# Expert bias rows made once per expert, added by VectorE, and a SiLU in the expert gate

### What does this kernel compute?

```python
def expert_block(args):
    toks, e = args
    xb = h_pad[toks]
    gu = (xb @ w_gu[e]).astype(jnp.float32) + b_gu[e].astype(jnp.float32)
    x_glu = jnp.minimum(gu[:, :f], SWIGLU_LIMIT)
    x_lin = jnp.clip(gu[:, f:], -SWIGLU_LIMIT, SWIGLU_LIMIT)
    act = (x_glu * jax.nn.sigmoid(SWIGLU_ALPHA * x_glu) * (x_lin + 1.0)).astype(h.dtype)
    return act @ w_down[e] + b_down[e]
```

### Which lines change?

The bias matmuls leave the blocks. TensorE makes the bias rows of an expert once, in banks 6 and 7, between the gate-up and the down sweep of the expert before; ScalarE copies them to SBUF. VectorE, in place of ScalarE, takes the first half of each product out of PSUM and adds the bias in the same instruction. The gate is `Silu(1.702 x)`, with 1/1.702 put into the linear half; the sum of a block is split into its gate half and its linear half, and `scale_rows(1)` follows the activation. The selector is copied for the next expert as soon as the rows of the present one are made.

```diff
             # ScalarE
             act.wait_ge(s_fill, 16)
+            act.wait_ge(s_bias_full, 1)
+            nc.scalar.activation(bias_gu_now, bank[6][:], ACT.Copy).then_inc(s_bias_now[0], 1)
             with act.Fori(0, E) as e:
                 nb, bs = plan_of(act, e)
+                act.wait_ge(s_yac, bs + 1)
+                nc.scalar.activation(bias_down_now, bank[7][:, 0:QC], ACT.Copy).then_inc(s_bias_now[1], 1)
                 with act.Fori(0, nb) as i:
                     b = bs + i
-                    act.wait_ge(s_ga, b + 1)
-                    act.wait_ge(DVb.sem, 5 * b + 1)
-                    nc.scalar.activation(gu_first, bank[0][:], ACT.Copy).then_inc(s_gac, 1)
                     act.wait_ge(s_ystore, 64 * bs + 1)
                     keep(b + e + 1, i)
                     DVb.wait(act, b, "glu")
-                    nc.scalar.activation(sig, glu, ACT.Sigmoid, scale=1.702).then_inc(s_sig, 1)
+                    nc.scalar.activation(sig, glu, ACT.Silu, scale=1.702).then_inc(s_sig, 1)
+                act.wait_ge(s_bias_full, e + 2)
+                act.wait_ge(s_gac, bs + nb + 1)
+                nc.scalar.activation(bias_gu_now, bank[6][:], ACT.Copy).then_inc(s_bias_now[0], 1)
                 keep(bs + nb + e + 1, nb)
                 with act.Fori(0, nb) as i:
                     b = bs + i
-                    act.wait_ge(s_da, b + 2)
-                    nc.scalar.activation(y_first, bank[2][:, 0:QC], ACT.Copy).then_inc(s_yac, 1)
                     ...
             # VectorE
             with dve.Fori(0, E) as e:
                 nb, bs = plan_of(dve, e)
-                dve.wait_ge(s_d, bs + 1)
-                V.tensor_copy(pick_now[:], bc(pick[:, bass.ds(e, 1)], [3 * E, BLK])).then_inc(s_pick, 1)
+                dve.wait_ge(s_bias_full, e + 1)
+                V.tensor_copy(pick_now[:], bc(pick[:, bass.ds(e + 1, 1)], [3 * E, BLK])).then_inc(s_pick, 1)
                 with dve.Fori(0, nb) as i:
                     b = bs + i
+                    dve.wait_ge(s_bias_now[0], e + 1)
+                    dve.wait_ge(s_ga, b + 1)
+                    dve.wait_ge(DVb.sem, 6 * b + 1)
+                    V.tensor_tensor(gu_first, bank[0][:], bias_gu_now, ALU.add).then_inc(s_gac, 1)
                     dve.wait_ge(s_xt, b + 2)
                     scale_rows(0)
                     shift_rows(0, b + 1)
                     dve.wait_ge(s_gu, b + 1)
                     dve.wait_ge(s_gac, b + 2)
-                    DVb.done(V.tensor_tensor(gu_sum, gu_first, bank[1][:], ALU.add), "sum")
+                    DVb.done(V.tensor_tensor(glu, gu_first[:, 0:QC], bank[1][:, 0:QC], ALU.add), "sum")
                     DVb.wait(dve, b, "sum")
                     DVb.done(V.tensor_scalar(glu, glu, 7.0, None, ALU.min), "glu")
-                    DVb.done(V.tensor_scalar(lin, lin, 7.0, -7.0, ALU.min, ALU.max), "lin")
+                    DVb.done(V.tensor_tensor(lin, gu_first[:, QC:2 * QC], bank[1][:, QC:2 * QC], ALU.add), "sum2")
+                    DVb.wait(dve, b, "sum2")
+                    DVb.done(V.tensor_scalar(lin, lin, 7.0, -7.0, ALU.min, ALU.max), "clip")
+                    DVb.wait(dve, b, "clip")
+                    DVb.done(V.tensor_scalar(lin, lin, 1.0, 1.0 / 1.702, ALU.add, ALU.mult), "lin")
+                    DVb.wait(dve, b, "lin")
+                    dve.wait_ge(s_sig, b + 1)
+                    DVb.done(V.tensor_tensor(act_rows, lin, sig, ALU.mult), "act")
                     scale_rows(1)
-                    dve.wait_ge(s_sig, b + 1)
-                    DVb.done(V.tensor_tensor(sig, glu, sig, ALU.mult), "m")
                     shift_rows(1, b + 1)
-                    DVb.wait(dve, b, "m")
-                    DVb.done(V.scalar_tensor_tensor(act_rows, lin, 1.0, sig, ALU.add, ALU.mult), "act")
                 with dve.Fori(0, nb) as i:
                     b = bs + i
+                    dve.wait_ge(s_da, b + 2)
+                    dve.wait_ge(s_yc, b + 1)
+                    V.tensor_tensor(y_first, bank[2][:, 0:QC], bias_down_now, ALU.add).then_inc(s_yac, 1)
                     ...
             # TensorE
+            def bias_rows_of(n):
+                pe.wait_ge(s_pick, n + 1)
+                pe.wait_ge(s_bias_now[0], n)
+                pe.wait_ge(s_bias_now[1], n)
+                for j in range(4):
+                    mm(bank[6][j * BLK:(j + 1) * BLK, :], pick_now[:], bias_gu[:, :, j * QC:(j + 1) * QC], start=True, stop=True)
+                for j in range(4):
+                    ins = mm(bank[7][j * BLK:(j + 1) * BLK, 0:QC], pick_now[:], bias[:, 2 * FF + j * QC:2 * FF + (j + 1) * QC],
+                             start=True, stop=True)
+                ins.then_inc(s_bias_full, 1)
                     # gate-up sweep, behind the matmuls of a block
-                        pe.wait_ge(s_pick, e + 1)
-                        for j in range(4):
-                            ins = mm(bank[1][j * BLK:(j + 1) * BLK, :], pick_now[:], bias_gu[:, :, j * QC:(j + 1) * QC],
-                                     start=False, stop=True)
                         ins.then_inc(s_gu, 1)
 
-                    pe.wait_ge(DVb.sem, 5 * (bs + nb) + 1)
+                    bias_rows_of(e + 1)
+                    pe.wait_ge(DVb.sem, 6 * (bs + nb) + 1)
                     turn_act(bs + nb + e)
                     # down sweep, behind the matmuls of a block
-                        for j in range(4):
-                            ins = mm(bank[3][j * BLK:(j + 1) * BLK, 0:QC], pick_now[:], bias[:, 2 * FF + j * QC:2 * FF + (j + 1) * QC],
-                                     start=False, stop=True)
                         ins.then_inc(s_d, 1)
```

More of the change, by code:

```diff
@@ L149, in trunk @@
         bias = sb("bias", [3 * E, 3 * FF], BF16)
-        pick = sb("pick", [3 * E, E], BF16)
+        pick = sb("pick", [3 * E, E + 2], BF16)
         pick_now = sb("pick_now", [3 * E, BLK], BF16)
@@ L165, in trunk @@
         af = lambda a, n: a_front[:, a:a + n]
+        sqj = lvl[:].rearrange("p l i -> p (l i)")[:, 512:1536]
         diag = af(0, D).rearrange("p (k n) -> p k n", k=KT)
@@ L174, in trunk @@
         y_first = af(1536, QC)
+        bias_down_now = af(1792, QC)
+        bias_gu_now = sqj[:, 8:8 + 2 * QC]
         gu_sum = af(3072, 2 * QC)
@@ L211, in trunk @@
         tokid = tail[:, 384:388]
-        sqj = tail[:, 512:1536]
         wout = ring[:, 6 * SLOT:8 * SLOT].rearrange("p (h n) -> p h n", h=H)
@@ L381, in trunk @@
         s_yac = sem("first_half_rows_copied")
-        DVb = Signal(sem("block_vector"), ["sum", "glu", "lin", "m", "act"], before=1)
+        DVb = Signal(sem("block_vector"), ["sum", "glu", "sum2", "clip", "lin", "act"], before=1)
+        s_bias_full = sem("bias_tile_full")
+        s_bias_now = sems("bias_tile_copied", 2)
         DVx = Signal(sem("block_rows_ready"), ["am", "aa", "bm", "ba"])
@@ L545, in _ @@
                 rr = slice(r * E, (r + 1) * E)
-                mark(pool.affine_select(out=pick[rr, :], in_=pick[rr, :], compare_op=ALU.not_equal, fill=1.0, base=0,
+                mark(pool.affine_select(out=pick[rr, 0:E], in_=pick[rr, 0:E], compare_op=ALU.not_equal, fill=1.0, base=0,
                                         pattern=[[-1, E]], channel_multiplier=1))
@@ L870, in _ @@
             PT_.wait(act, 0, "ids")
-            nc.scalar.activation(sqj[:, 1:2], ones[:, 0:1], ACT.Copy).then_inc(s_gac, 1)
-            nc.scalar.activation(sqj[:, 2:3], ones[:, 0:1], ACT.Copy).then_inc(s_yac, 1)
             nc.scalar.activation(sqj[:, 3:4], ones[:, 0:1], ACT.Copy).then_inc(s_kept, 1)
@@ L1362, in _ @@
             V.memset(gu_first, 0.0).then_inc(s_yc, 1)
+            V.memset(gu_sum, 0.0).then_inc(s_gac, 1)
+            V.memset(y_first, 0.0).then_inc(s_yac, 1)
             for n in range(2):
@@ L1365, in _ @@
                 shift_rows(n, 0)
+            V.tensor_copy(pick_now[:], bc(pick[:, 0:1], [3 * E, BLK])).then_inc(s_pick, 1)
             with dve.Fori(0, E) as e:
                 nb, bs = plan_of(dve, e)
-                dve.wait_ge(s_d, bs + 1)
-                V.tensor_copy(pick_now[:], bc(pick[:, bass.ds(e, 1)], [3 * E, BLK])).then_inc(s_pick, 1)
+                dve.wait_ge(s_bias_full, e + 1)
+                V.tensor_copy(pick_now[:], bc(pick[:, bass.ds(e + 1, 1)], [3 * E, BLK])).then_inc(s_pick, 1)
                 with dve.Fori(0, nb) as i:
                     b = bs + i
+                    dve.wait_ge(s_bias_now[0], e + 1)
+                    dve.wait_ge(s_ga, b + 1)
+                    dve.wait_ge(DVb.sem, 6 * b + 1)
+                    V.tensor_tensor(gu_first, bank[0][:], bias_gu_now, ALU.add).then_inc(s_gac, 1)
                     dve.wait_ge(s_xt, b + 2)
@@ L1798, in turn_act @@
                 ins.then_inc(s_at, 1)
+            def bias_rows_of(n):
[8 more added lines that the diff above has]
+                ins.then_inc(s_bias_full, 1)
+            pe.wait_ge(s_pick, 1)
+            VT.wait(pe, 0, "tok_of")
```

(22 more changed lines are left out.)

### Where does the old version spend its time?

One profiled execution on the slowest core, in us unless ns is written; L12 is line 12 of the kernel. 1 busy time (PEld: TensorE's weight loads), 2 busy tenths in 40 slices (PEclk: granted clock), 3 DMA queues, 4 the chain that ended last, 5 costly groups with the idle time before them and its releaser, 6 DMA issues.

```text
span 2227.4 us, 45578 instructions
## 1 busy us (share of the span) xinstructions
PE 1831.2 (82%) x16061; PEld 1007.9 (45%) x16062; DVE 833.5 (37%) x2146; ACT 605.2 (27%) x1177; POOL 485.8 (22%) x749
## 2 busy tenths in 40 slices
PE   3678889888898886857889997889988698998880
PEld 2456757667575664442333432333333243333330
DVE  2446666566665653221223121222222122222226
ACT  3222222322223230112333232332323233233231
POOL 4332614326143250000111110111111011111113
PEclk8789999999999996958999998999999899999995
DMA  9312012020120123319997969979889958979985
GB/s 309 111 59 76 23 53 66 9 75 19 57 66 9 57 76 145 148 64 376 385 407 290 352 250 390 398 279 369 315 317 403 410 216 345 380 285 404 405 325 191
DMA packets 144026, 496.47 MB, mean 223 GB/s; under 512 B 13264, under 2 KB 56345, under 8 KB 111129
## 3 DMA queue, kind: packets, MB, share of 16 engines
q1 hardware_dynamic: 119346, 455.03, 52.9%
q0 software_dynamic: 8256, 27.40, 3.7%
q10 hardware_dynamic: 16391, 13.60, 1.9%
HBM read 481.43 MB, written 22.94 MB: 226 GB/s over the span
## 4 chain that ended last, share of the span: by engine, by line
PE 65%; DMA 12%; DVE 12%; issue 6%; ACT 3%; SPq 1%; POOL 1%; ACTq 0%; DVEq 0%; POOLq 0%
PE psum L1824 17%; PE psum L1848 13%; PE psum L1513 8%; DMA ring<-in_moe_w_gu 5%; DMA a_front<-xs,tok_now 4%; PE psum L1573 3%; PE psum L1566 3%; PE psum L1740 2%; PE psum L1523 2%; PE psum L1781 2%; PE psum L1797 2%; DMA ys<-a_front 2%; PE psum L1581 1%; PE psum L1664 1%; PE psum L1684 1%
## 5 line engine op out<-in xcount | busy, mean ns | idle before, releaser
L1824 PE MATMUL psum<-ring,a_front 128*32 128x512 f32 x5056 | 590.0, 606 | 51.5 <-issue 25.7
L1848 PE MATMUL psum<-ring,a_front 128*32 128x256 f32 x5056 | 327.9, 419 | 12.8 <-POOL a_front L649 10.7
L1824 PEld LDWEIGHTS psum<-ring,a_front 128*32 128x32 f32 x5056 | 154.8, 111 | 383.0 <-issue 339.2
L1513 PE MATMUL psum<-a_front,ring 128*128 128x512 f32 (+1 forms) x640 | 267.7, 532 | 3.3 <-ACT decays L715 2.2
L1848 PEld LDWEIGHTS psum<-ring,a_front 128*32 128x32 f32 x5056 | 177.3, 120 | 148.9 <-issue 68.6
L630 POOL COPY tok_now<-tok_of 32x1 uint32 (+1 forms) x81 | 14.4, 178 | 812.2 <-PE psum L1781 651.2
L585 POOL TENSOR_TENSOR ring<-ring,lvl 128x384 f32<-128x384 f32 x96 | 108.1, 1126 | 315.9 <-DVE ring L1050 315.9
L891 ACT ACT_TABLE_LOAD x79 | 101.4, 1283 | 275.2 <-PE psum L1824 275.0
L1392 DVE TENSOR_TENSOR a_front<-a_front,psum 128x256 f32 x79 | 33.3, 421 | 351.9 <-PE psum L1853 348.7
L1378 DVE TENSOR_TENSOR a_front<-a_front,psum 128x512 f32<-128x512 f32 x79 | 54.3, 687 | 279.4 <-PE psum L1831 279.4
L1513 PEld LDWEIGHTS psum<-a_front,ring 128*128 128x128 f32 x640 | 111.2, 200 | 40.2 <-issue 32.4
(11 more groups left out here) (283 smaller groups left out, 2440.1 us busy)
## 6 DMA issues: line engine op xcount, KB each, us to landing
ring<-in_moe_w_gu SPq DMA_DIRECT2D x128, 2048.0 KB, 17.3
ring<-in_moe_w_down SPq DMA_DIRECT2D x64, 2048.0 KB, 20.3
ring<-in_ada_w SPq DMA_DIRECT2D x12, 2048.0 KB, 10.2
ring<-in_gdn_w_in SPq DMA_DIRECT2D x32, 512.0 KB, 5.3
ys<-a_front ACTq DMA_DIRECT2D x316, 32.0 KB
ys<-in_x POOLq DMA_DIRECT2D x1, 8192.0 KB, 31.8
ring<-in_gdn_w_out SPq DMA_DIRECT2D x1, 4096.0 KB, 13.0
x_sb<-in_x ACTq DMA_DIRECT2D x1, 2048.0 KB, 8.7
```

The costliest lines, as they stand in the source:

```text
L1513: ins = mm(b[:, 0:n_tok], win[:, q, k, :], hT[:, k, lo:lo + n_tok], start=(k == 0), stop=(k == KT - 1))
L1824: ins = mm(bank[q // 2][j * BLK:(j + 1) * BLK, :], xT[:, 2 * q + k, :], w[:, k, :, j * QC:(j + 1) * QC], start=(q % 2 == 0 and k == 0), st ...
L1848: ins = mm(bank[2 + q][j * BLK:(j + 1) * BLK, 0:QC], act_now[:, 4 * q + k, :], w[:, k, j * QC:(j + 1) * QC], start=(k == 0), stop=(q == 0 ...
```

### How long did it take before?

| | |
|---|---|
| time, median of 3 | 2225.7 us (2225.53 to 2227.95) |
| profiled execution: time, span | 2229.21 us, 2227.4 us |
| TensorE, VectorE, ScalarE, GpSimd busy | 82%, 37%, 27%, 22% of the span |
| chain that ended last | PE 65%, DMA 12%, DVE 12%, issue 6% |
| of it: gate-up matmuls L1824, down matmuls L1848 | 17%, 13% |
| of it: gate-up weights, gather of token rows | 5%, 4% |
| table loads of ScalarE at L891 and at L895 | 79 each, 1283 ns each |
| weights, gate-up and down | 128 and 64 transfers of 2048 KB |

### What did the forecast say?

TensorE was taken to set the pace among the experts, with the weights a second limit close behind. Savings of 17, 9 and 10 us make 36; about a third lost leaves 24, so 2203 us, range 2180 to 2217.

### Faster or slower?

Change in run time: -0.74%.

| | before | changed |
|---|---|---|
| median of 13 runs | 2227.95 us | 2210.28 us |
| profiled execution: time, span | 2229.21, 2227.4 us | 2208.1, 2206.1 us |
| ratio to before, 95% interval | | 0.9926, 0.9907 to 0.9945 |

The change is worth 0.74%, about 17 us (by the interval 12 to 21), inside the forecast's range; the time is 7 us above the forecast's 2203.

What follows compares the result with a forecast made beforehand.

Steps and rivals of the forecast that it cites:

- The bias matmuls cost 0.22 us per gate-up block and 0.12 us per down block: At each block's end on TensorE, bias matmuls outlast the product; removing them saves 17 us and 9 us over 79 blocks.
- the shorter chain: Between the sweeps TensorE idles 2.64 us for VectorE's chain; a narrower first sum and one product fewer save 0.3 us, 10 us for 32 experts.
- the gross sum of 36: Among the experts, gate-up bias 17 us, down bias 9 us and the shorter chain 10 us, before any loss.
- The last step of the forecast: For the whole kernel, the 24 us that remain after the loss lead to a predicted 2203 us.
- The rows made once per expert cost nothing: Between the sweeps, the bias rows, made 32 times, fall into TensorE's idle stretch and should cost nothing.
- About a third is lost to the weights and the gather: Among the experts, gathered rows or weights arrive last in place of TensorE, as in 9% of the chain; 24 of 36 us remain.
- What VectorE takes over finds it idle: In the expert blocks, the additions that VectorE takes over find it idle; no size was given.
- such a load as the way to a slower kernel: Between the sweeps of every expert, a ScalarE table load of 1.28 us costs 41 us against 24, giving about 2243 us.
- A one in four chance that the bias rows keep the clock up: At down sweep starts, idling shortened to about 2 us keeps the clock up in many experts; up to 54 us, one in four.

### Why was the prediction right, and where it was not?

The forecast was 2203 us, in a range of 2180 to 2217; the measured time is 2210.28 us, against 2227.95 before, a ratio of 0.9926 (0.9907 to 0.9945).

The main cause of the gain is that two pieces left TensorE's path among the experts: the bias matmuls in every block, and a quarter of a microsecond of VectorE's chain between the sweeps. With the matmuls put back alone the ratio was 0.9960, so they are worth 0.34% (roughly 0.1 to 0.6 by the two intervals); the new gate alone, in the kernel before, gave 0.9970 (0.9953 to 0.9987), 0.30%. Their sum, 0.64%, is most of the 0.74%. More was to be had: with one table load per expert in place of the loads in every block, the changed kernel gains another 7 to 11 us, and these loads are what the forecast missed.

Point by point:

- *The bias matmuls cost 0.22 us per gate-up block and 0.12 us per down block, 26 us; the shorter chain 0.3 us per expert, 10 us.* The sizes hold where they can be read: without either, the stretch from the product's end to the transposition went from 2.86 to 2.39 us, and with the gate alone to 2.58. When the weights' transfer was halved in both kernels, the change was worth 38 us by the medians and 33 by the ratios, near the gross sum of 36, but that is in part luck: 24.5 of the 44.3 us between the two profiles lie in the first blocks of the down sweeps, of which 13 in place of 27 began at the half clock, and the sum has no such term; TensorE's waits for token rows that VectorE modulated late took 9.5 us back. (The last step of the forecast is 1 us off: 24 us from 2225.7 leave 2202.)
- *The rows made once per expert cost nothing.* They run inside the wait, while VectorE works; right.
- *About a third is lost to the weights and the gather.* The mechanism is right: TensorE's wait for gate-up weights rose from 24.2 to 36.7 us and that for gathered rows from 7.8 to 12.0. Half of the 36 us was lost, but not all of it there: with one table load per expert the same change is worth 25 us by the medians and 27 by the ratio, so the net loss beside the table loads is about the forecast's third. That is partly luck, since the share was taken from the chain that ended last, and the chain shows who sets the end now, not how soon the next in line takes over when the first gets shorter.
- *What VectorE takes over finds it idle.* True for VectorE, but the step missed what ScalarE loses. Its copy of the first half had carried a table load at a harmless moment. Without that copy, the load comes ahead of ScalarE's copy of the transposed activation, behind the wait for the stored rows, and a second one follows ahead of the SiLU. The prediction named such a load as the way to a slower kernel, but in all 32 experts; it made the wait between the sweeps long in three one-block experts (from about 3.4 to 4.2 us) and held up token rows in four blocks. With a SiLU of one column at the head of each expert, so that one load there serves the whole expert, the kernel took 2203.78 us, 0.9878 (0.9860 to 0.9897) of before: 11 us better than the change as made by the ratios, 7 by the medians, and the long waits were gone.
- *A one in four chance that the bias rows keep the clock up.* They did in some experts: down sweeps that began at the half clock fell from 25 to 18 of 32, and their first blocks from 160.1 to 148.4 us. As a whole the clock did not rise: its mean over an execution was 0.912 in the runs of both kernels. With such matmuls put into the gap and nothing taken away, the mean rose to 0.916 and the count of slow starts fell to 18 as well, but the time only to 0.9984 (0.9968 to 1.0000) of before, 4 us and not clear of zero.

What stays open: how the loss divides between the weights, the gather and the clock that TensorE loses behind longer waits. With half the weights the count of slow starts fell further, from 27 to 13, so that run does not part them cleanly, and it also freed the gather. Nor was the kernel before run with one table load per expert; there the same three one-block experts waited about 0.6 us longer than the others (3.4 against 2.86 us), so some 2 us of the 7 to 11 may have been there already.

### What carries over to other kernels?

Where a second limit lies close behind the first, as DMA engines busy at 0.88 behind TensorE, a sum of what leaves the first need not arrive in full: here 36 us came down to about 26, and to 17 with the table loads. When a copy moves to another engine, look at what it carried besides its work; a table load that was free ahead of it may come back behind a wait. The Trainium skill, "ScalarE: Activation LUTs", section "Table sets: the hidden batching unit", says that cheap functions such as copy are in every set; the trace agrees, since after one SiLU at the head of an expert no copy in it needed a load, though in the changed kernel a load stood ahead of a copy in each of 79 blocks. Ordering the first activation of a loop by that would have saved 7 to 11 us.

### What did the runs show of the hardware?

More matmuls can end a sweep earlier: with 16 useless ones in a wait of 2.86 us the down sweeps of 32 experts took 321.5 us in place of 331.6, as 18 in place of 25 of them began at the half clock (1.2 GHz). The mean granted clock was 0.916 over 12 such runs, against 0.912 over 17 of the kernel before. The same wait of 2.39 us was followed by a granted clock of 0.60 in one expert and 1.00 in another, so the length of the wait alone does not tell.
